# RMSNorm sums in a macaron decoder: GpSimd adds the squares ahead of one ones-matmul a tile, and the pooled branch has one buffer

## What was changed

The norms add up the squares of the eight feature slices on GpSimd into an f32 buffer, and write the last sum as bf16 into a buffer of squares; one matmul against the ones follows. The form with eight matmuls stays for the first half of layer 0 and for the four final norms of the last tail. The PSUM bank is taken only at the matmul. The pooled branch has one buffer in place of two for its input and one for its difference, shared by its two feature slices (c = 0 and 1).

```diff
-        PTt = sb("PTt", [128, 2, 16 + MXT], F32)
-        dT = sb("dT", [128, 2, MXT], BF16)
+        PTt = sb("PTt", [128, 1, 16 + MXT], F32)
+        dT = sb("dT", [128, 1, MXT], BF16)
+        accb = sb("accb", [128, 2, MXT], F32)
+        pacc = BufPool(1)
-        rPT = [Res(), Res()]
-        rdT = [Res(), Res()]
+        rPT = [Res()] * 2
+        rdT = [Res()] * 2
-        def norm_tile(b0, b1, gcol, dst, dres, cls=0):
+        def norm_tile(b0, b1, gcol, dst, dres, cls=0, direct=False):
             t0, t1 = b0 * 128, b1 * 128
             NT = t1 - t0
-            h = pG.new()
-            for i in range(4):
+            def square(i):
                 q = psq.new()
                 P.add("act", [...activation(out=sqb[:, q.i, :, 0:NT]..., in_=X[:, b0:b1, 2 * i:2 * i + 2, :], func=AF.Square)],
                       t_act(2 * NT), ...)
-                P.add("pe", [mm(lambda: gb(h)[:, 0:NT], lambda: onesm[:], lambda q=q, j=j: sqb[:, q.i, j, 0:NT],
-                                i == 0 and j == 0, i == 3 and j == 1) for j in range(2)],
-                      t_mm(NT, NT), rd=[q, rks], wr=[h], cls=cls)
+                return q
+            def lane(ap):
+                return ap[:, :, 0:NT]
+            if direct:
+                ...   # the four squares and eight matmuls as before
+            else:
+                ac = pacc.new()
+                q0 = square(0)
+                q1 = square(1)
+                P.add("pool", [lambda e: e.tensor_tensor(out=lane(accb), in0=lane(sqb[:, q0.i, :, :]), in1=lane(sqb[:, q1.i, :, :]), op=ALU.add)],
+                      t_pool(2 * NT), rd=[q0, q1], wr=[ac], cls=cls)
+                for i in (2, 3):
+                    q = square(i)
+                    P.add("pool", [lambda e, q=q: e.tensor_tensor(out=lane(accb), in0=lane(accb), in1=lane(sqb[:, q.i, :, :]), op=ALU.add)],
+                          t_pool(2 * NT), rd=[q], wr=[ac], cls=cls)
+                r = psq.new()
+                P.add("pool", [lambda e: e.tensor_tensor(out=sqb[:, r.i, 0, 0:NT], in0=accb[:, 0, 0:NT], in1=accb[:, 1, 0:NT], op=ALU.add)],
+                      t_pool(NT), rd=[ac], wr=[r], cls=cls)
+                h = pG.new()
+                P.add("pe", [mm(lambda: gb(h)[:, 0:NT], lambda: onesm[:], lambda: sqb[:, r.i, 0, 0:NT], True, True)],
+                      t_mm(NT), rd=[r, rks], wr=[h], cls=cls)
             P.add("act", [lambda e: e.activation(out=gb(h)[:, 0:NT], in_=gb(h)[:, 0:NT], func=AF.Sqrt, ...)], ...)
...
-                        final([(a0, a1)])
+                        final([(a0, a1)], True)
...
-            norm_half(l, SPLIT, l * 24)
+            norm_half(l, SPLIT, l * 24, direct=l == 0)
```

More of the change, by code:

```diff
@@ L517, in cv @@
             return cvec[:, col:col + n]
-        def norm_tile(b0, b1, gcol, dst, dres, cls=0):
+        def norm_tile(b0, b1, gcol, dst, dres, cls=0, direct=False):
             t0, t1 = b0 * 128, b1 * 128
             NT = t1 - t0
-            h = pG.new()
-            for i in range(4):
+            def square(i):
                 q = psq.new()
-                P.add("act", [lambda e, q=q, i=i: e.activation(out=sqb[:, q.i, :, 0:NT].rearrange("p k (b t) -> p b k t", t=128),
+                P.add("act", [lambda e, : e.activation(out=sqb[:, q.i, :, 0:NT].rearrange("p k (b t) -> p b k t", t=128),
@@ new lines, in lane @@
+            def lane(ap):
+                return ap[:, :, 0:NT]
+            if direct:
+                h = pG.new()
+                for i in range(4):
+                    q = square(i)
+                    P.add("pe", [mm(lambda: gb(h)[:, 0:NT], lambda: onesm[:], lambda q=q, j=j: sqb[:, q.i, j, 0:NT],
+                                    i == 0 and j == 0, i == 3 and j == 1) for j in range(2)],
+                          t_mm(NT, NT), rd=[q, rks], wr=[h], cls=cls)
+            else:
[5 more added lines that the diff above has]
+                for i in (2, 3):
+                    q = square(i)
+                    P.add("pool", [lambda e, q=q: e.tensor_tensor(out=lane(accb), in0=lane(accb), in1=lane(sqb[:, q.i, :, :]), op=ALU.add)],
[3 more added lines that the diff above has]
+                      t_pool(NT), rd=[ac], wr=[r], cls=cls)
+                h = pG.new()
+                P.add("pe", [mm(lambda: gb(h)[:, 0:NT], lambda: onesm[:], lambda: sqb[:, r.i, 0, 0:NT], True, True)],
+                      t_mm(NT), rd=[r, rks], wr=[h], cls=cls)
@@ L537, in norm_tile, with norm_half @@
                       t_dve(NT), rd=[h, rcv] + [rX[b][k] for b in range(b0, b1)], wr=dres(k), cls=cls)
-        def norm_half(b0, b1, gcol):
+        def norm_half(b0, b1, gcol, direct=False):
             for (a0, a1) in split_tiles(b0, b1):
                 norm_tile(a0, a1, gcol, lambda k, a0=a0, a1=a1: tv(H[:, k, a0 * 128:a1 * 128]),
-                          lambda k, a0=a0, a1=a1: [rH[b][k] for b in range(a0, a1)])
+                          lambda k, a0=a0, a1=a1: [rH[b][k] for b in range(a0, a1)], direct=direct)
         def ffn(fid, hb0, b0, b1, mode, tail=None):
@@ L720, in pool_tile @@
                 if a0 > zb0 or not first:
-                    P.add("pool", [lambda e: e.tensor_copy(out=PTt[:, c, 0:16], in_=carry[:, c, :])], 0.25, rd=[rcar], wr=[rPT[c]])
-                P.add("act", [lambda e: e.activation(out=PTt[:, c, 16 + off:16 + off + N], in_=gb(g)[:, 0:N], func=AF.Copy)],
+                    P.add("pool", [lambda e: e.tensor_copy(out=PTt[:, 0, 0:16], in_=carry[:, c, :])], 0.25, rd=[rcar], wr=[rPT[c]])
+                P.add("act", [lambda e: e.activation(out=PTt[:, 0, 16 + off:16 + off + N], in_=gb(g)[:, 0:N], func=AF.Copy)],
                       t_act(N), rd=[g], wr=[rPT[c]])
-                P.add("pool", [lambda e: e.tensor_copy(out=carry[:, c, :], in_=PTt[:, c, NT:NT + 16])], 0.25, rd=[rPT[c]], wr=[rcar])
+                P.add("pool", [lambda e: e.tensor_copy(out=carry[:, c, :], in_=PTt[:, 0, NT:NT + 16])], 0.25, rd=[rPT[c]], wr=[rcar])
                 SA, SB = pE.new(), pE.new()
@@ L730, in pool_tile @@
                 lo = ulo - 14
-                P.add("pool", [lambda e: e.tensor_tensor(out=ev(SA)[:, lo:U], in0=PTt[:, c, lo:U], in1=PTt[:, c, lo - 1:U - 1], op=ALU.add)],
+                P.add("pool", [lambda e: e.tensor_tensor(out=ev(SA)[:, lo:U], in0=PTt[:, 0, lo:U], in1=PTt[:, 0, lo - 1:U - 1], op=ALU.add)],
                       tp, rd=[rPT[c]], wr=[SA, SB])
@@ L744, in diff @@
                     P.add("dve", [lambda e: e.scalar_tensor_tensor(
-                        out=dT[p0:p1, c, ulo - 16:NT], in0=ev(S)[p0:p1, ulo:U],
-                        scalar=cvec[p0:p1, 60 + c:61 + c], in1=PTt[p0:p1, c, ulo:U], op0=ALU.mult, op1=ALU.subtract)],
+                        out=dT[p0:p1, 0, ulo - 16:NT], in0=ev(S)[p0:p1, ulo:U],
+                        scalar=cvec[p0:p1, 60 + c:61 + c], in1=PTt[p0:p1, 0, ulo:U], op0=ALU.mult, op1=ALU.subtract)],
                           t_dve(no) * 1.3, rd=[S, rPT[c], rc], wr=[rdT[c]])
@@ L752, in diff @@
                             in1=poolc[p0:p1, c * 16:(c + 1) * 16], op=ALU.mult)], 0.2, rd=[S, rc], wr=[rt16])
-                        P.add("dve", [lambda e: e.tensor_tensor(out=dT[p0:p1, c, u0 - 16:u0], in0=t16[p0:p1, :],
-                                                                in1=PTt[p0:p1, c, u0:u0 + 16], op=ALU.subtract)], 0.2, rd=[rt16, rPT[c]], wr=[rdT[c]])
+                        P.add("dve", [lambda e: e.tensor_tensor(out=dT[p0:p1, 0, u0 - 16:u0], in0=t16[p0:p1, :],
+                                                                in1=PTt[p0:p1, 0, u0:u0 + 16], op=ALU.subtract)], 0.2, rd=[rt16, rPT[c]], wr=[rdT[c]])
                 diff(0, 64, SA)
@@ L758, in pool_tile @@
                 P.add("pe", [mm(lambda: gb(g)[:, 0:no], lambda: BD[:, c * 128:(c + 1) * 128],
-                                lambda: dT[:, c, ulo - 16:NT], True, True)], t_mm(no), rd=[rdT[c], rBD], wr=[g])
+                                lambda: dT[:, 0, ulo - 16:NT], True, True)], t_mm(no), rd=[rdT[c], rBD], wr=[g])
                 P.add("act", [lambda e: e.activation(out=H[:, 6 + c, o0 * 128:a1 * 128], in_=gb(g)[:, 0:no],
@@ L908, in build_program, with final @@
         finals = []
-        def final(tl):
+        def final(tl, direct=False):
             for (a0, a1) in tl:
                 t0, t1 = a0 * 128, a1 * 128
-                norm_tile(a0, a1, 48, lambda k, a0=a0, a1=a1: xs(a0, a1, k), lambda k, a0=a0, a1=a1: [rX[b][k] for b in range(a0, a1)], cls=0)
+                norm_tile(a0, a1, 48, lambda k, a0=a0, a1=a1: xs(a0, a1, k), lambda k, a0=a0, a1=a1: [rX[b][k] for b in range(a0, a1)], cls=0, direct=direct)
                 for k in range(0, 8, 4):
```

## The computation

```python
D_MODEL, BATCH, SEQ, DEPTH, D_FF, EPS = 1024, 2, 8192, 2, 2816, 1e-6

def rms_norm(x, g):
    xf = x.astype(jnp.float32)
    y = xf * lax.rsqrt(jnp.mean(xf * xf, axis=-1, keepdims=True) + EPS)
    return (y * g.astype(jnp.float32)).astype(x.dtype)

for l in range(DEPTH):
    h = rms_norm(x, ffn1_norm[l])
    x = x + 0.5 * swiglu(h, ffn1_w_gate[l], ffn1_w_up[l], ffn1_w_down[l])
    h = rms_norm(x, mix_norm[l])
    z = h @ w_in[l]                      # 1536 columns: q, k, v, u, g, p
    # A: attention over a window of 128 with sinks, 8 heads of 64
    # B: gelu(u) * (tril(W) rms_norm(gelu(g)) + b), in chunks of 128
    # C: causal means over 2/4/8/16 tokens minus the token, a linear map per group
    x = x + concat(y_attn, y_gmlp, y_pool) @ w_out[l]
    h = rms_norm(x, ffn2_norm[l])
    x = x + 0.5 * swiglu(h, ffn2_w_gate[l], ffn2_w_up[l], ffn2_w_down[l])
return rms_norm(x, final_norm)
```

## Where the time went without the edit

| | before |
|---|---|
| time, median of 3 (range) | 2463.38 us (2461.89 to 2471.23) |
| profiled execution, its time | 2467.19 us |
| its span, slowest core | 2465.7 us (all cores 2451.0 to 2465.7) |
| TensorE busy | 2381.8 us, 97% |
| VectorE busy | 1452.5 us, 59% |
| ScalarE busy | 799.0 us, 32% |
| GpSimd busy | 441.8 us, 18% |
| granted TensorE clock, all cores | 0.994 to 0.996 |
| chain that ended last, by engine | TensorE 92%, VectorE 2%, DMA 2%, issue 2%, ScalarE 1% |
| chain, DMA of transposed softmax tiles | 1% |
| chain, DMA of x at the start | 1% |

### Its profile

One profiled execution on the slowest core, in us unless ns is written; L12 is line 12 of the kernel. 1 busy time (PEld: TensorE's weight loads), 2 busy tenths in 40 slices (PEclk: granted clock), 3 DMA queues, 4 the chain that ended last, 5 costly groups with the idle time before them and its releaser, 6 DMA issues.

```text
span 2465.7 us, 48699 instructions; the slowest of 8 cores (2451.0 to 2465.7 us)
## 1 busy us (share of the span) xinstructions
PE 2381.8 (97%) x15916; PEld 1535.0 (62%) x15916; DVE 1452.5 (59%) x3095; ACT 799.0 (32%) x1811; POOL 441.8 (18%) x642
## 2 busy tenths in 40 slices
PE   5999999999999999999999999999999999999997
PEld 2566666655666665666666666766666777666664
DVE  4633366876557876633345336488656589583336
ACT  3311155432255433411132114633314644351112
POOL 0100003430014430000000010153000344100000
PEclk9999999999999999999999999999999999999998
DMA  8444435564435764444444454456444466364443
GB/s 210 76 67 66 72 59 85 85 80 76 65 61 90 96 87 73 68 69 69 68 70 70 77 78 69 78 84 92 63 72 74 82 97 104 59 127 71 69 70 94
DMA packets 145397, 198.78 MB, mean 81 GB/s; under 512 B 78080, under 2 KB 112000, under 8 KB 144512
## 3 DMA queue, kind: packets, MB, share of 16 engines
q0 software_dynamic: 66640, 159.93, 42.3%
q1 hardware_dynamic: 78512, 35.73, 7.1%
HBM read 329.83 MB, written 8.39 MB: 137 GB/s over the span
## 4 chain that ended last, share of the span: by engine, by line
PE 92%; DVE 2%; DMA 2%; issue 2%; ACT 1%; POOL 0%; SPq 0%; DVEq 0%; ACTq 0%; POOLq 0%
PE PS L466 92%; DMA s_PTs<-s_Pm 1%; DMA s_X<-xT 1%; DVE s_H L535 0%; DVE s_X L585 0%; POOL s_Pm L794 0%; ACT s_Eb L788 0%; DVE s_aT L572 0%; DVE s_stm L569 0%; DVE PS L533 0%; ACT s_sqb L525 0%; DVE s_X L535 0%; DVE s_smb L786 0%; ACT s_stm L567 0%; ACT L564 0%
## 5 line engine op out<-in xcount | busy, mean ns | idle before, releaser
L466 PE MATMUL PS<-s_H,s_FW 128*128 128x384 bf16 (+1 forms) x8448 | 1351.2, 318 | 15.0 <-DVE s_stm L569 7.6
L466 PEld LDWEIGHTS PS<-s_H,s_FW 128*128 128x128 bf16 x8448 | 826.3, 98 | 483.3 <-issue 29.9
L466 PE MATMUL PS<-s_aT,s_FW 128*128 128x384 bf16 (+1 forms) x4264 | 675.8, 316 | 13.8 <-DVE s_X L585 6.8
L572 DVE TENSOR_TENSOR s_aT<-s_stm,PS 128x384 bf16<-128x384 f32 x528 | 278.2, 528 | 495.8 <-PE PS L466 487.7
L466 PEld LDWEIGHTS PS<-s_aT,s_FW 128*128 128x128 bf16 x4264 | 412.9, 98 | 250.3 <-issue 22.8
L585 DVE SCALAR_TENSOR_TENSOR s_X<-PS,s_X 128x384 f32<-128x384 f32 (+1 forms) x776 | 404.0, 527 | 181.5 <-PE PS L466 177.7
L564 ACT ACTIVATE s_stm<-PS 128x384 f32<-128x384 f32 (+1 forms) x264 | 127.2, 483 | 743.5 <-PE PS L466 743.4
L466 PE MATMUL PS<-s_H,s_MW 128*128 128x384 bf16 (+2 forms) x1632 | 253.5, 313 | 0.9 <-DVE s_H L535 0.6
L593 POOL DMA_DIRECT2D s_FW<-wgu x176 | 96.7, 549 | 745.5 <-PE PS L466 711.4
L601 POOL DMA_DIRECT2D s_FW<-wdn x128 | 92.3, 721 | 731.6 <-PE PS L466 707.7
L567 ACT ACTIVATE s_stm<-PS 128x384 f32<-128x384 f32 (+1 forms) x264 | 121.8, 465 | 305.7 <-PE PS L466 272.0
(11 more groups left out here) (68 smaller groups left out, 1044.6 us busy)
## 6 DMA issues: line engine op xcount, KB each, us to landing
s_FW<-wgu POOLq DMA_DIRECT2D x176, 512.0 KB, 5.3
s_FW<-wdn POOLq DMA_DIRECT2D x64, 384.0 KB, 4.8
s_FW<-wdn POOLq DMA_DIRECT2D x64, 320.0 KB, 4.4
s_MW<-win POOLq DMA_DIRECT2D x24, 512.0 KB, 5.5
s_MW<-wout POOLq DMA_DIRECT2D x16, 512.0 KB, 5.2
s_X<-xT SPq DMA_DIRECT2D x5, 1536.0 KB, 19.2
out<-s_X SPq DMA_DIRECT2D x6, 768.0 KB, 3.7
out<-s_X SPq DMA_DIRECT2D x6, 512.0 KB, 5.6
```

The costliest lines, as they stand in the source:

```text
L466: return lambda e: e.matmul(out(), lhsT=lhsT(), rhs=rhs(), start=start, stop=stop)
L572: P.add("dve", [lambda e: e.tensor_tensor(out=aT[:, j, l0:l1], in0=stm[:, s.i, 0:NT], in1=fb(u)[:, 0:NT], op=ALU.mult)], t_dve(NT), rd=[s, ...
```

## A guess before measuring

TensorE was taken to bound the kernel, busy 2381.8 of 2465.7 us. From 2463 us, 38 us of matmuls go and 12 us of delays come back: 2437 us, between 2423 and 2462.

## On the chip

Change in run time: -1.3%.

The changed kernel took 2432.97 us (median of 4 runs, lowest 2430.33) against 2462.64 us before; the ratio is 0.9866, 95% interval 0.9839 to 0.9892, so 27 to 40 us faster (0.0108 and 0.0161 of 2462.64). One of the four took 2693.22 us with the cores of one die at a granted clock of 0.88 to 0.89; ratios are of runs without such a die, here 2430.33, 2431.34 and 2434.59 us. On another chip the ratio was 0.9876 (0.9858 to 0.9894).

A forecast was written before the change was run, and what follows sets the result against it.

The forecast's parts named there:

- 38 us less work on TensorE: In 36 of 43 norm tiles, eight matmuls become one: 203 of 384 columns save 33 us, 49 of 256 save 5.
- the condition: On TensorE, a matmul that goes away is worth its slot unless its absence makes TensorE wait; no size given.
- The chains of GpSimd adds give back 12 us.: Later roots count once per norm group where TensorE has nothing else; three or four such places, 12 us given back.
- GpSimd takes 1.44 us for 768 elements, 5.2 us a tile, 180 us in all.: Four GpSimd adds a tile: 1.44 us each, 0.84 the last, some 180 us on an engine that has room.
- The root comes 3.5 us later.: In a changed norm tile, two squares and the adds take about 6.8 us where four squares took 3.4.
- VectorE still sets the pace of consecutive tiles.: In norm groups, VectorE's 2.58 us reciprocal and eight products set the pace, so the root's delay should count once per group.
- The pooled branch in one buffer costs nothing.: The shared buffer delays the pooled branch's second half by a few us, under other matmuls; given nothing.
- The other side: GpSimd's order and the serial pooled branch idle TensorE 4 us more in each of twelve norm groups: 2473 us; slower, 0.10.

## Review

### Why the prediction was right

**The main cause.** The kernel became faster because TensorE, busy for 97% of the span, lost 252 matmuls, and their slots were on the path. With the change in full and each ones-matmul given eight times instead of once, in the same order, the kernel's mean span over the cores rose from 2425.6 to 2463.4 us, against 2459.1 before the change: 37.8 us, of which 37.2 are TensorE's busy time and 0.6 its idle time. By its timed runs that kernel is 7 to 24 us slower than before. So the rest of the change, with eight matmuls a norm, makes nothing faster; but its order is what lets the whole of the slots through, as shown below.

**"38 us less work on TensorE" (252 slots of 0.163 us for 384 columns).** Right: 37.2 us by that run, 0.158 us a slot. That nearly all of it would reach the time was in part luck: the prediction named the condition, that TensorE must not wait for want of these matmuls, and gave it no price. In the order of the kernel before, it didn't hold (below).

**"The chains of GpSimd adds give back 12 us."** The sign was right, the size too large, and the net was smaller still. TensorE waits 13.1 us for the last add, close to the 12 forecast. But with the adds cut to 16 elements in the same order that wait fell by 11.0 us to 2.1, TensorE's mean idle time by only 5.3 us, and the span by 9.0: about half of the wait stood in for others that end a little later. In the sum over all causes TensorE idles 82.7 us against 80.5 before, 2 us more. The smaller term accounts for a kernel at 2431 to 2433 us and not at 2437.

**"GpSimd takes 1.44 us for 768 elements, 5.2 us a tile, 180 us in all."** Low: 1.64 us and 1.00 us for the last, 5.9 us a tile (3 x 1.64 + 1.00), 201 us in all. The slope had been taken between two forms, a plain add of 398 elements at 862 ns and a multiply with a broadcast operand of 512 at 1039 ns. From the plain add alone, 862 / 398 x 768 is 1.66 us. The Trainium skill (GPSIMD Engine Reference, section 3.1) gives about 2.6 cycles an element for two inputs, at 1.2 GHz, an estimate of 1.66 us for 768 elements and 0.83 for 384; the trace agrees at 768 (1.64), while the last add, of 384, took 1.00 us.

**"The root comes 3.5 us later."** The difference is right: over the 36 changed tiles, on the slowest core, the median time from the start of the first square to the root went from 11.6 to 15.0 us, 3.4 us more. Both times are longer than the 3.4 and 6.8 us that the prediction added up, because the squares of a tile don't follow each other directly on ScalarE.

**"VectorE still sets the pace of consecutive tiles."** Wrong, and it is the step that mattered beyond its size. Before, two reciprocals of a group start 7.7 us apart in the median, near the time of a reciprocal (2.58 us) and its eight products. In the changed kernel they start 11.4 us apart, and in one group, from 664 to 688 us on core 2, 11.5 and 12.1 us. It isn't the length of the adds that does this: cut to 0.24 us each in the same order, they leave the two distances of that group at 11.5 and 12.1 us, and the median at 10.7. The order laid around the adds does it.

This slower pace is no loss. When seven of the eight ones-matmuls were left out of the kernel before and no adds put in, it ran at 0.9947 of its time in the old order and at 0.9943 in an order laid for it: TensorE lost 29 to 32 us of busy time but waited 14 to 17 us longer. Neither a later PSUM bank (0.9961) nor squares that needn't wait for TensorE (0.9969) mended that. The changed kernel does more and is faster, 0.9866 and 0.9876. On one chip, TensorE idles for 83.8 us in the changed kernel and for 98.9 in the last of those without adds; with adds of 16 elements, almost the same work, for 77.4. So 15 to 20 us hang on the order of the other engines.

In the traces the difference is that without the adds the norms come 7 to 8 us apart, VectorE has next to no idle time (14.7 of 15.2 us busy), and its part of the feed-forward holds TensorE up (14.8 us of waits in all, against 4.4 in the changed kernel). The kernel before had the same jam and TensorE filled it with the ones-matmuls, 105 matmuls in 15.0 us against 90 in 15.2. That this pace is the reason was read from the traces and not isolated by a run: an order with norms spaced out but without adds wasn't tried. It isn't the whole of it, for with the bank taken at the first square the reciprocals keep their distance (11.1 us in the median) and TensorE still idles 89.4 us.

**"The pooled branch in one buffer costs nothing."** Right: alone it measured 1.0009 (1.0000 to 1.0019), at most 5 us.

**The other side, GpSimd's order holding up mixers and squares, for 2473 us.** It didn't happen. ScalarE's squares do wait for the adds, 34.8 us in all on the slowest core, but TensorE's total idle time rose by 2 us, not by 4 us in each of twelve groups.

**What stays open.** With the PSUM bank taken at the first square again, the changed kernel measured 0.9899 (0.9880 to 0.9917), and TensorE idled 6.7 us longer. The planner moved squares by some 20 us for it, so this mixes the bank with the order; in the order without adds the late bank was worth nothing. The busy time of TensorE in the replanned kernels without adds, 2349 us, is also 6 us above the changed kernel's for the same number of matmuls. The mean granted clock, 0.992 against 0.993, makes some 3 us of it (an estimate, 0.0012 of 2343); for the rest no run tells why.

### What to carry to other kernels

On an engine that is busy for 97% of the span, price a removed instruction by its slot in a stream, and expect all of it only if the engines behind it keep up: here the same 252 slots were worth 38 us with one order of the rest, 33 after what came with them, and 11 to 15 with the orders of the kernels without adds. Where a planner with a cost model lays the order, a change of durations is also a change of order. Keep the order frozen while instructions are added or taken away, and measure the order apart. A later result isn't always a loss: here the norms came further apart on VectorE, which the feed-forward shares, and TensorE waited less (read from the traces, not isolated).

### What the runs showed of the hardware that was not expected

- A GpSimd add of 768 elements took the same time with two bf16 inputs (1631 ns) as with one f32 and one bf16 input (1637 ns). Adds of 32 and of 16 elements still took 245 and 222 ns in the median.
- The chain that ended last puts 2% of its length, some 49 us, on the GpSimd adds. Cutting the adds to 16 elements shortened the mean span by 9.0 us. So the share of that chain was five times what the removal gave.
- A wait of TensorE that the profile puts down to one producer was worth about half of its length: 11.0 us of it went away, and 5.3 us of idle time.
